# The squared relu of both MLPs is transposed by 32x32 blocks on VectorE and a pass through DRAM instead of by TensorE

## The chip, the core and the metric

The kernel runs on one core of a Trainium2 chip. The metric is the time of one execution on the device in microseconds (us). The engines are PE (TensorE, the matrix engine), DVE (VectorE), ACT (ScalarE), POOL (GpSimd) and SP (SyncE), which here issues nearly all loads. Each engine runs its own instructions in order and waits for the others by semaphores; a DMA is issued by an engine's queue and lands later.

## The reference

A decoder trunk of two layers over 256 rows of 2048 numbers, all in float32. Each layer has a token mixer (differential attention in layer 0, sliding-window attention with sinks in layer 1) and then a dense MLP; around each sub-layer stand a modulation by a condition vector `c` and a layer norm:

```
mod = silu(c) @ w_ada[i] + b_ada[i]          # six vectors: shift, scale, gate for mixer and MLP
h = x * (1 + scale) + shift
y = square(relu(h @ w_up)) @ w_down          # (256 x 2048) @ (2048 x 8192), then (256 x 8192) @ (8192 x 2048)
x = layer_norm(ALPHA * x + (1 + gate) * y)
```

The change touches only `square(relu(...))` of the two MLPs, whose values have to be turned so that the 8192 hidden features lie on the partitions for the second product.

## The kernel before

**Blocks and subtiles.** The work of the products is a row of blocks. A block is 2048 rows of a weight matrix by 512 columns, for all 256 rows of x: 8 subtiles of 256 weight rows, 12 matmuls of 128x128 by 512 each. The 12 come from a split in two: every float32 value is written as hi + lo, both in the rounded type that PE takes, and PE adds hi*hi, hi*lo and lo*hi. ACT makes `w_hi` of a subtile (`split_hi`, line 504), DVE makes `w_lo` in place of the raw weights (`split_lo`, line 866). `w_hi` has 6 slots and `raw` 5 quarters of a block (1 MB each, two subtiles), so ACT may be 6 subtiles ahead of PE, and SP's loads 10. SP issues the loads of a block's four quarters in order, with the tiles of `w_ada` between them (`load_block`, 512 KB each, four slots).

**One MLP.** An MLP has four quarters of the 8192 hidden features. A quarter is four up blocks (512 features each) and four down blocks. In the loop over `b`, the index is i = b % 8, one less than the block's number, so that the blocks with i = 0 to 3 are those that follow an up block and the fourth of these is the first down block. In such a block the chunk of the up block before it is made ready:

- PE's `block_` runs subtiles 0 and 1, waits for the relu and turns the chunk by 8 transposes (`turn_up`, line 1524) into PSUM, and then goes on with subtile 2.
- ACT, after `split_hi(1)`, waits until PE has ended the up block and writes the relu from PSUM to `R` (line 529); after `split_hi(4)` it waits for the transposes and squares them twice, into `SQ` in float32 and into `f_hi` in the rounded type (lines 536, 537).
- DVE, after `split_lo(4)`, waits for that and subtracts `f_hi` from `SQ` into `f_lo` (line 996).

The first down block needs three chunks at its start and the fourth at its subtile 6 (`f_needs`).

**What else is in the loop.** DVE multiplies the tiles of `w_ada` by `c` and adds them up (`ada_tile`, line 894). In MLP 0 six or seven stand in each block, after the splits 0, 1, 3, (4), 5, 6, 7; in MLP 1 one or two, after split 5 (or 1 and 5). In the first four blocks of an MLP DVE also does two instructions of the layer norm's affine after split 7 (lines 1251, 1252). Every two or three blocks of MLP 0 a finished modulation vector is taken out after split 6 (line 925). Order within each engine is fixed by hand: `block_` of each engine names the subtile after which a hook runs. SP, too, is in order: a tile of `w_ada` that has no free slot, because DVE has not added the tile four before it, holds up the weights behind it:

```python
for q in range(Q):
    load_raw(Q * b.n + q, src(q))
    for n in ada:
        if n // 2 == q:
            load_ada(ada_of())
```

Of the kernel before, what the change touches and what calls it, by code (L numbers as in the profile page):

```python
# [8 lines left out]
F32 = mybir.dt.float32  # L9
F32R = mybir.dt.float32r  # L10
BF16 = mybir.dt.bfloat16
ALU = mybir.AluOpType
# [4 lines left out]
P = 128  # L17
D = 2048
S = 256
NT = S // P  # L20
# [36 lines left out]
MASKED = -1e30  # L57

T0_FIRST = 2
T0_B = T0_FIRST + 16 + 4 * QUARTERS  # L60

# [67 lines left out]
class State:  # L129

    def __init__(self):
        self.block = Count()
        self.ada = Count()
        self.t0 = Count()
        self.t1 = Count()
        self.rope = Count()
        self.up = Count()
        self.bc = [0, 0]
        self.bc_units = [0, 0]
        self.h = 0  # L140
        self.affine = 0
        self.steps = 0


def trunk(nc, x_in, c_in, w_ada, b_ada, ln_mix_g, ln_mix_b, ln_mlp_g, ln_mlp_b, w_up, w_down,
          a_w_qkv, a_w_o, a_lambda_q1, a_lambda_k1, a_lambda_q2, a_lambda_k2, a_subln_g,
          b_w_qkv, b_b_qkv, b_sinks, b_w_o, b_b_o, ident_in, mask_in, rope_a_in, rope_b_in, out):
    with ExitStack() as ctx:

        place = [-(-nc.sbuf_base // 32) * 32]  # L150

# [52 lines left out]
        gsub = sb("gsub", [P, 2])  # L204
        R, RR, SQ = work[:, 0], work[:, 1], work[:, 2]


# [99 lines left out]
        v_placed = sem("v_placed")  # L307
        kv_bias_arrived = sem("kv_bias_arrived")

        def bank(c):  # L310
# [184 lines left out]
        def _(act):  # L495
# [35 lines left out]
            def up_square(j):  # L531
# [8 lines left out]
                return run  # L540

            def turned_half(dst, t, scale):

# [216 lines left out]
            def mlp(layer, site, base):  # L760
# [3 lines left out]
                for b in range(8 * QUARTERS - 1):  # L764
# [5 lines left out]
                    if layer == 1 and b == 8 * QUARTERS - 3:  # L770
                        hk[0] = load_last_rows
                    block_(before=up_relu if i < 4 else None, later=(4, up_square(i)) if i < 4 else None, hooks=hk)

# [78 lines left out]
        def _(dve):  # L852
# [115 lines left out]
            def block_(before=None, later=None, n0=0, n1=SUB, ada=(), hooks=None, beside=None, at=2):  # L968
                for n in range(n0, n1):
# [3 lines left out]
                    if beside:  # L973
                        beside(SUB * st.block.n + n)
                    if later and n == 4:
                        later()
                    if hooks and n in hooks:
# [14 lines left out]
            def up_lo(i):  # L992

                def run():
                    dve.wait_ge(t_free[0], st.t0.at(1))
                    dve.tensor_tensor(f_lo[:, 4 * i:4 * i + 4], chunk(SQ), f_hi[:, 4 * i:4 * i + 4].bitcast(F32),  # L996
                                      ALU.subtract).then_inc(f_ready, 1)
                    st.t0.n += 1
                return run

# [384 lines left out]
            def mlp(layer, site, g):  # L1385
# [5 lines left out]
                for b in range(8 * QUARTERS - 1):  # L1391
# [9 lines left out]
                    if b < NCH:  # L1401
                        hooks[7] = affine(site, b)
                    block_(before=(down_last if last else down_add)(i - 4) if i >= 4 else None,
                           later=up_lo(i) if i < 4 else None, ada=mlp_pieces(b, halves), hooks=hooks)

# [109 lines left out]
        def _(pe):  # L1515
# [388 lines left out]
            def turn_up_count():  # L1904
                turn_up()
                st.up.n += 1

            def mlp(layer, site, base):
                block_first(site, base)
                halves, gate_at = MLP_HALVES[layer], MLP_GATE[layer]  # L1910

                def one(i, hooks, last=False):
                    if i < 4:
                        hooks[1] = turn_up_count

# [113 lines left out]
```

## Time and profile before

| what | value |
|---|---|
| time, median of 3 runs (range) | 2239.21 us (2238.89 to 2240.21) |
| the profiled execution: span, first to last instruction | 2237.4 us |
| PE busy | 2177.3 us (97%), 10080 matmuls |
| DVE busy | 1679.0 us (75%) |
| ACT busy | 986.3 us (44%) |
| DMA | 596.41 MB, mean 267 GB/s |
| granted TensorE clock, mean | 0.993 |

The page also cuts the span into 40 slices of 56 us. Each digit is the busy share of an engine in tenths, PEclk the granted clock in tenths of full speed; MLP 0 lies in slices 10 to 21, MLP 1 in 27 to 40:

```profile
PE   6999999999999999999999999999999999999997
DVE  6899989887997887888787888676664555464557
ACT  1134544445433533443444655546434433443442
PEclk9899999999999999999999999999999999999999
DMA  9999898877999999999986643366666666666663
```

The profiled execution is the program on one core. Its page gives the span; the 1.8 us to the median of the runs are what the page does not give apart. Busy times of matmuls overlap, since PE is pipelined: their pitch is read from a timeline, not from their mean. A DMA's time is from its issue to its landing and includes what its queue still had to do before it.

### The profile page before, as it was taken

Reading aid. Unit: us, or ns where it says so; the run is one execution under the profiler, and the core shown is the slowest. Engines: PE = TensorE matmul, PEld = TensorE weight load, DVE = VectorE, ACT = ScalarE, POOL = GpSimd, SP = SyncE. Lnnn points to the kernel's source line nnn. Section 1 sums busy time; section 2 is a strip of 40 time slices with the busy share of each in tenths; the row PEclk is TensorE's granted clock in tenths of the full one; section 3 lists DMA queues with packets and bytes.
Section 4 is the critical chain, followed back from the end, with each engine's and each line's share of the span. In section 5 each row is a group of like instructions: output and inputs, shape, how many; then the busy total and the mean of one; then the engine's idle time right before and its main releaser. Section 6 shows DMA issues by size and latency. Waiting matters only on the chain.

```text
span 2237.4 us, 26047 instructions
## 1 busy us (share of the span) xinstructions
PE 2177.3 (97%) x10080; PEld 1804.8 (81%) x10080; DVE 1679.0 (75%) x1803; ACT 986.3 (44%) x1338; POOL 33.8 (2%) x53
## 2 busy tenths in 40 slices
PE   6999999999999999999999999999999999999997
PEld 6887888878888888888887787778888888888885
DVE  6899989887997887888787888676664555464557
ACT  1134544445433533443444655546434433443442
POOL 0001000000000000000000000000000000000000
PEclk9899999999999999999999999999999999999999
DMA  9999898877999999999986643366666666666663
GB/s 359 385 340 333 321 329 303 295 246 264 364 367 325 344 376 325 329 385 354 322 283 207 191 139 127 120 201 200 224 224 221 208 237 198 215 221 223 221 225 108
DMA packets 262591, 596.41 MB, mean 267 GB/s; under 512 B 13426, under 2 KB 14788, under 8 KB 262468
## 3 DMA queue, kind: packets, MB, share of 16 engines
q1 hardware_dynamic: 254800, 579.45, 74.1%
q10 hardware_dynamic: 7668, 15.30, 2.1%
q8 instruction: 80, 1.31, 0.2%
q14 instruction: 43, 0.35, 0.0%
HBM read 592.60 MB, written 2.10 MB: 266 GB/s over the span
## 4 chain that ended last, share of the span: by engine, by line
PE 88%; DVE 8%; DMA 1%; issue 1%; ACT 1%; SPq 0%; POOL 0%; DVEq 0%; ACTq 0%; POOLq 0%
PE pair L1630 25%; PE pair L1632 25%; PE pair L1631 25%; DVE acc L881 2%; DVE w_lo L866 1%; PE turn L1524 1%; PE pair L1888 1%; PE pair L1890 1%; PE pair L1889 1%; PE pair L1650 1%; PE pair L1652 1%; PE pair L1651 1%; PE turn L1959 1%; DMA y<-in_w_ada_dram 1%; PE turn L1940 1%
## 5 line engine op out<-in xcount | busy, mean ns | idle before, releaser
L866 DVE TENSOR_TENSOR w_lo<-raw,w_hi 128x1024 fp32r<-128x1024 f32 x712 | 852.3, 1220 | 238.0 <-ACT w_hi L504 232.3
L504 ACT ACTIVATE w_hi<-raw 128x1024 fp32r<-128x1024 f32 x712 | 727.2, 1058 | 630.3 <-PE pair L1632 298.5
L1630 PE MATMUL pair<-w_hi,h_hi 128*128 128x512 f32 x1456 | 580.9, 399 | 1.5 <-DVE w_lo L866 0.7
L1632 PE MATMUL pair<-w_hi,h_lo 128*128 128x512 f32 x1456 | 567.9, 390 | 0.0
L1631 PE MATMUL pair<-w_lo,h_hi 128*128 128x512 f32 x1456 | 567.0, 389 | 0.0
L1630 PE MATMUL pair<-w_hi,f_hi 128*128 128x512 f32 x1056 | 413.9, 392 | 0.1
L1632 PE MATMUL pair<-w_hi,f_lo 128*128 128x512 f32 x1056 | 411.2, 389 | 0.0
L1631 PE MATMUL pair<-w_lo,f_hi 128*128 128x512 f32 x1056 | 410.8, 389 | 0.0
L894 DVE SCALAR_TENSOR_TENSOR acc<-ada_w,cvec,acc 128x1024 f32<-128x1024 f32 x300 | 383.9, 1280 | 2.0 <-DVE x L1252 0.9
L1630 PEld LDWEIGHTS pair<-w_hi,h_hi 128*128 128x128 f32 x1456 | 273.5, 188 | 57.8 <-issue 2.3
L1632 PEld LDWEIGHTS pair<-w_hi,h_lo 128*128 128x128 f32 x1456 | 273.2, 188 | 58.1
L1631 PEld LDWEIGHTS pair<-w_lo,h_hi 128*128 128x128 f32 x1456 | 273.7, 188 | 55.7 <-issue 1.2
L1630 PEld LDWEIGHTS pair<-w_hi,f_hi 128*128 128x128 f32 x1056 | 198.2, 188 | 42.1 <-issue 1.0
L1631 PEld LDWEIGHTS pair<-w_lo,f_hi 128*128 128x128 f32 x1056 | 198.3, 188 | 41.6 <-issue 1.0
L1632 PEld LDWEIGHTS pair<-w_hi,f_lo 128*128 128x128 f32 x1056 | 198.2, 188 | 41.5
L529 ACT ACTIVATE work<-pair 128x1024 f32<-128x1024 f32 x32 | 32.9, 1029 | 277.4 <-PE pair L1632 277.4
L1006 DVE TENSOR_TENSOR y<-pair,y 128x1024 f32<-128x1024 f32 x30 | 36.7, 1224 | 112.9 <-PE pair L1632 112.9
L996 DVE TENSOR_TENSOR f_lo<-work,f_hi 128x1024 fp32r<-128x1024 f32 x32 | 39.2, 1226 | 69.5 <-ACT f_hi L537 69.5
L536 ACT ACTIVATE work<-turn 128x1024 f32<-128x1024 f32 x32 | 32.8, 1026 | 75.0 <-PE turn L1524 75.0
L1888 PE MATMUL pair<-w_hi,f_hi 128*128 128x512 f32 x128 | 53.6, 419 | 1.9 <-DVE f_lo L1440 1.9
L1890 PE MATMUL pair<-w_hi,f_lo 128*128 128x512 f32 x128 | 50.1, 391 | 0.0
L1889 PE MATMUL pair<-w_lo,f_hi 128*128 128x512 f32 x128 | 49.9, 390 | 0.0
(186 smaller groups left out, 1648.7 us busy)
## 6 DMA issues: line engine op xcount, KB each, us to landing
ada_w<-in_w_ada_dram SPq DMA_DIRECT2D x320, 512.0 KB, 6.1
raw<-in_w_up_dram SPq DMA_DIRECT2D x128, 1024.0 KB, 5.7
raw<-in_w_down_dram SPq DMA_DIRECT2D x128, 1024.0 KB, 5.3
raw<-in_a_w_qkv_dram SPq DMA_DIRECT2D x48, 1024.0 KB, 7.6
ada_f<-in_w_ada_dram SPq DMA_DIRECT2D x44, 512.0 KB, 11.5
raw<-in_b_w_qkv_dram SPq DMA_DIRECT2D x20, 1024.0 KB, 5.1
raw<-in_a_w_o_dram SPq DMA_DIRECT2D x16, 1024.0 KB, 6.5
raw<-in_b_w_o_dram SPq DMA_DIRECT2D x16, 1024.0 KB, 5.1
```

Source lines behind the costliest of these rows:

```text
L504: act.activation(w_hi[:, (b.n * SUB + n) % SPLITS], raw[:, slot, k:k + 2], ACT.Copy).then_inc(hi_ready, 1)
L866: dve.tensor_tensor(w_lo[:, slot, k:k + 2], raw[:, slot, k:k + 2], w_hi[:, (b.n * SUB + n) % SPLITS].bitcast(F32), ALU.subtract).then_inc( ...
L881: ins = dve.scalar_tensor_tensor(dst, src, cvec[:, n % KT:n % KT + 1], dst, ALU.mult, ALU.add)
L894: ins = dve.scalar_tensor_tensor(acc[:, half], src, cvec[:, kt:kt + 1], acc[:, half], ALU.mult, ALU.add)
L996: dve.tensor_tensor(f_lo[:, 4 * i:4 * i + 4], chunk(SQ), f_hi[:, 4 * i:4 * i + 4].bitcast(F32), ALU.subtract).then_inc(f_ready, 1)
L1006: dve.tensor_tensor(cols(y, j), pair[:, pp], cols(y, j), ALU.add).then_inc(evacuated, 1)
L1630: pe.matmul(o, hi[:, kt, at], w[:, k], start=kt == 0, stop=False)
L1631: pe.matmul(o, hi[:, kt, at], wl[:, k], start=False, stop=False)
L1632: mm = pe.matmul(o, lo[:, kt, at], w[:, k], start=False, stop=kt == KT - 1)
L1888: pe.matmul(o, f_hi[:, kt, at], w[:, k], start=kt == 0, stop=False)
L1889: pe.matmul(o, f_hi[:, kt, at], wl[:, k], start=False, stop=False)
L1890: mm = pe.matmul(o, f_lo[:, kt, at], w[:, k], start=False, stop=kt == KT - 1)
```

## The change

PE transposes nothing in the MLPs any more. For each chunk the turn is made in five steps: ACT writes the relu into `R` and its square into `SQ` in an order of blocks; one DVE instruction transposes every 32x32 block of `SQ` into `RR`; ACT stores `RR` (512 KB) to a DRAM tensor `through`; ACT fetches it back in four DMAs, one for each group of 32 partitions of `R`, in runs of 1 KB, so that the blocks come to the partitions on which they belong; ACT copies `R` into `f_hi` and DVE subtracts into `f_lo`.

Their places: the relu and the square stand after `split_hi(2)` (the relu stood after 1), the DVE transpose after `split_lo(2)`, the store after `split_hi(3)`, the fetches after `split_hi(4)`, the copy into `f_hi` after `split_hi(6)`, `f_lo` after `split_lo(6)` (it stood after 4). The store waits for the transpose, the fetches for the store's landing, the copy for the fetches' landing, all on ACT's queue; a layer norm load that stood at ACT's hook 6 moves to 7. `BY_DMA = (0, 1)` names the MLPs for which this is done. The diff, without its empty lines:

```diff
--- before.py
+++ after.py
@@ -56,8 +56,10 @@
 MASKED = -1e30
+BY_DMA = (0, 1)
 T0_FIRST = 2
-T0_B = T0_FIRST + 16 + 4 * QUARTERS
+T0_B = T0_FIRST + 16 + (0 if 0 in BY_DMA else 4 * QUARTERS)
 CHUNKS = [(0, 0), (0, 1), (1, 0), (1, 1), (0, 2), (1, 2), (0, 3), (1, 3)]
 HALF = 4
@@ -135,6 +137,7 @@
         self.t1 = Count()
         self.rope = Count()
         self.up = Count()
+        self.turned = Count()
         self.bc = [0, 0]
         self.bc_units = [0, 0]
         self.h = 0
@@ -147,6 +150,7 @@
           b_w_qkv, b_b_qkv, b_sinks, b_w_o, b_b_o, ident_in, mask_in, rope_a_in, rope_b_in, out):
     with ExitStack() as ctx:
+        through = nc.dram_tensor("through", (P, NCH, NT * P), F32).ap()
         place = [-(-nc.sbuf_base // 32) * 32]
         def sb(name, shape, dt=F32, at=None):
@@ -203,6 +207,16 @@
         small = sb("small", [P, 2, 8, 4])
         gsub = sb("gsub", [P, 2])
         R, RR, SQ = work[:, 0], work[:, 1], work[:, 2]
+        def up_rows(tile):
+            return tile.rearrange("p t n -> p (t n)")
+        def by_quadrant(tile, j):
+            return tile[:, 4 * j:4 * j + 4].rearrange("p m (t a e) -> p a (m t) e", t=NT, a=4)
+        back = up_rows(R).rearrange("p (a k e) -> p a k e", a=4, e=32)
         flat = y.rearrange("p t d -> p (t d)")
@@ -306,6 +320,11 @@
         vb_ready = sem("vb_ready")
         v_placed = sem("v_placed")
         kv_bias_arrived = sem("kv_bias_arrived")
+        up_squared = sem("up_squared")
+        up_blocks = sem("up_blocks")
+        up_stored = sem("up_stored")
+        up_back = sem("up_back")
+        up_hi_ready = sem("up_hi_ready")
         def bank(c):
@@ -539,6 +558,41 @@
                     st.up.n += 1
                 return run
+            def up_relu_square(b, pp):
+                block_done(b)
+                wait(act, f_ready, st.up.at())
+                act.activation(up_rows(R).rearrange("p (m t n) -> p t m n", m=4, t=NT),
+                               pair[:, pp].rearrange("p t (m n) -> p t m n", m=4), ACT.Relu).then_inc(evacuated, 1)
+                act.wait_ge(evacuated, b + 3)
+                act.activation(up_rows(SQ).rearrange("p (c k e) -> p k c e", c=4, e=32),
+                               up_rows(R).rearrange("p (k c e) -> p k c e", c=4, e=32),
+                               ACT.Square).then_inc(up_squared, 1)
+            def up_store():
+                n = st.turned.n
+                act.wait_ge(up_blocks, n + 1)
+                act.dma_start(through.rearrange("p c e -> p (c e)"), up_rows(RR)).then_inc(up_stored, 16)
+            def up_fetch():
+                n = st.turned.n
+                act.wait_ge(up_stored, 16 * (n + 1))
+                for c in range(4):
+                    act.dma_start(up_rows(R)[32 * c:32 * c + 32].rearrange("p (a e) -> p a e", a=4),
+                                  through[:, c].rearrange("(a p) e -> p a e", a=4)).then_inc(up_back, 16)
+            def up_hi(j):
+                def run():
+                    n = st.turned.n
+                    act.wait_ge(up_back, 64 * (n + 1))
+                    act.activation(by_quadrant(f_hi, j), back, ACT.Copy).then_inc(up_hi_ready, 1)
+                    st.turned.n += 1
+                    st.up.n += 1
+                return run
             def turned_half(dst, t, scale):
                 def run():
@@ -769,6 +823,15 @@
                             hk[0] = load_gate_bias(layer, 5, half)
                     if layer == 1 and b == 8 * QUARTERS - 3:
                         hk[0] = load_last_rows
+                    if layer in BY_DMA:
+                        if i < 4:
+                            affine_at_6 = hk.get(6)
+                            hk[3], hk[4] = up_store, up_fetch
+                            hk[6] = up_hi(i)
+                            if affine_at_6:
+                                hk[7] = affine_at_6
+                        block_(before=up_relu_square if i < 4 else None, hooks=hk, at=2)
+                        continue
                     block_(before=up_relu if i < 4 else None, later=(4, up_square(i)) if i < 4 else None, hooks=hk)
             ln_rows["now"] = (ln_mix_g[0], ln_mix_b[0])
@@ -972,8 +1035,8 @@
                         before(st.block.at(-1), (st.block.n - 1) % 2)
                     if beside:
                         beside(SUB * st.block.n + n)
-                    if later and n == 4:
-                        later()
+                    if later and n == later[0]:
+                        later[1]()
                     if hooks and n in hooks:
                         hooks[n]()
                     for m in ada:
@@ -996,6 +1059,20 @@
                     dve.tensor_tensor(f_lo[:, 4 * i:4 * i + 4], chunk(SQ), f_hi[:, 4 * i:4 * i + 4].bitcast(F32),
                                       ALU.subtract).then_inc(f_ready, 1)
                     st.t0.n += 1
+                return run
+            def up_turn(b, pp):
+                dve.wait_ge(up_squared, st.turned.n + 1)
+                dve.transpose(up_rows(RR), up_rows(SQ)).then_inc(up_blocks, 1)
+            def up_rest(j):
+                def run():
+                    dve.wait_ge(up_hi_ready, st.turned.n + 1)
+                    dve.tensor_tensor(by_quadrant(f_lo, j), back, by_quadrant(f_hi, j).bitcast(F32),
+                                      ALU.subtract).then_inc(f_ready, 1)
+                    st.turned.n += 1
                 return run
             def down_add(j):
@@ -1400,8 +1477,11 @@
                         hooks[5] = known_mlp
                     if b < NCH:
                         hooks[7] = affine(site, b)
+                    if layer in BY_DMA and i < 4:
+                        block_(before=up_turn, later=(6, up_rest(i)), ada=mlp_pieces(b, halves), hooks=hooks)
+                        continue
                     block_(before=(down_last if last else down_add)(i - 4) if i >= 4 else None,
-                           later=up_lo(i) if i < 4 else None, ada=mlp_pieces(b, halves), hooks=hooks)
+                           later=(4, up_lo(i)) if i < 4 else None, ada=mlp_pieces(b, halves), hooks=hooks)
             mlp(0, 1, 0)
@@ -1905,13 +1985,16 @@
                 turn_up()
                 st.up.n += 1
+            def chunk_left():
+                st.up.n += 1
             def mlp(layer, site, base):
                 block_first(site, base)
                 halves, gate_at = MLP_HALVES[layer], MLP_GATE[layer]
                 def one(i, hooks, last=False):
                     if i < 4:
-                        hooks[1] = turn_up_count
+                        hooks[1] = chunk_left if layer in BY_DMA else turn_up_count
                     if last and i == 6:
                         block_tail(f_hi, f_lo, site=(2, None)[layer])
```

## Rows read from the trace of the kernel before

**Rows 1.** The page: busy time of the engines; the last chain, by engine.
```profile
PE 2177.3 (97%) x10080; PEld 1804.8 (81%) x10080; DVE 1679.0 (75%) x1803; ACT 986.3 (44%) x1338; POOL 33.8 (2%) x53
PE 88%; DVE 8%; DMA 1%; issue 1%; ACT 1%; SPq 0%; POOL 0%; DVEq 0%; ACTq 0%; POOLq 0%
```

**Rows 2.** Windows: us, busy (count) per engine, PEclk, DMA share, GB/s.
```profile
522.30:1146.70 624.40, 624.40 (x2845) 517.39 (x2844) 527.34 (x463) 267.11 (x270) 0.00 (x0) 1.00 0.96 345
1500.00:2140.00 640.00, 637.16 (x2879) 526.83 (x2878) 352.38 (x315) 285.46 (x308) 4.20 (x2) 1.00 0.66 217
789.90:812.20 22.30, 22.30 (x104) 18.57 (x103) 22.27 (x21) 8.04 (x8) 0.00 (x0) 1.00 1.04 399
```

**Rows 3.** Timeline in MLP 1: start us, us, engine, line, tiles [idle before, releaser].
```profile
1574.85 0.39 PE L1630 MATMUL pair<-w_hi,h_hi 128*128 128x512 f32 x1
1575.05 1.03 ACT L529 ACTIVATE work<-pair 128x1024 f32<-128x1024 f32 x1 [9.69 <-PE pair L1632]
1580.30 1.03 PE L1524 MATMUL turn<-ident,work 128*128 128x128 f32 x8
1597.70 1.03 ACT L529 ACTIVATE work<-pair 128x1024 f32<-128x1024 f32 x1 [9.66 <-PE pair L1632]
1612.29 1.06 ACT L504 ACTIVATE w_hi<-raw 128x1024 fp32r<-128x1024 f32 x1 [1.59 <-PE pair L1632]
1615.01 1.06 ACT L504 ACTIVATE w_hi<-raw 128x1024 fp32r<-128x1024 f32 x1 [1.66 <-PE pair L1632]
```

**Rows 4.** Groups by line: shapes, count, busy us, mean ns, idle before and releaser.
```profile
L1524 PE MATMUL turn<-ident,work 128*128 128x128 f32 x256 | 33.2, 272 | 0.0
L529 ACT ACTIVATE work<-pair 128x1024 f32<-128x1024 f32 x32 | 32.9, 1029 | 277.4 <-PE pair L1632 277.4
L891 DVE TENSOR_SCALAR acc<-ada_w,cvec 128x1024 f32<-128x1024 f32 x20 | 15.0, 748 | 0.0
L866 DVE TENSOR_TENSOR w_lo<-raw,w_hi 128x1024 fp32r<-128x1024 f32 x712 | 852.3, 1220 | 238.0 <-ACT w_hi L504 232.3 <-POOL y L1511 1.4 <-POOL y L1502 1.4
L894 DVE SCALAR_TENSOR_TENSOR acc<-ada_w,cvec,acc 128x1024 f32<-128x1024 f32 x300 | 383.9, 1280 | 2.0 <-DVE x L1252 0.9 <-DVE gate L937 0.4 <-DVE gate L952 0.4
L1252 DVE TENSOR_TENSOR x<-x,bc 128x1024 f32<-128x1024 f32 x12 | 14.7, 1225 | 0.4
L925 DVE TENSOR_REDUCE mod<-turn 128x8 f32<-128x1024 f32 x8 | 9.8, 1219 | 1.8 <-PE turn L1548 1.8
```

**Rows 5.** Timeline of ACT's queue: first and fifth of eight loads in a row.
```profile
2163.56 0.33 ACTq L604 DMA_DIRECT2D ada_w<-in_ln_mlp_g_dram  x1
...
2165.42 0.45 ACTq L604 DMA_DIRECT2D ada_w<-in_ln_mlp_g_dram  x1
```

**Rows 6.** DMA issues: loads mid-MLP 0 (two); ACT's; MLP 1's; final store; line 350.
```profile
ada_w<-in_w_ada_dram SPq DMA_DIRECT2D x25, 512.0 KB, 6.8
raw<-in_w_up_dram SPq DMA_DIRECT2D x5, 1024.0 KB, 9.6
bc<-in_b_ada_dram ACTq DMA_DIRECT2D x1, 512.0 KB, 8.2
raw<-in_w_down_dram SPq DMA_DIRECT2D x5, 1024.0 KB, 5.0
out_dram<-x SPq DMA_DIRECT2D x8, 256.0 KB, 2.1
DMA to landing us min/median/max: 3.5/6.1/14.5
```

**Rows 7.** Timeline of one block in MLP 0: ACT's relu, two of DVE, SP.
```profile
725.94 1.03 ACT L529 ACTIVATE work<-pair 128x1024 f32<-128x1024 f32 x1 [7.80 <-PE pair L1632]
737.17 1.28 DVE L894 SCALAR_TENSOR_TENSOR acc<-ada_w,cvec,acc 128x1024 f32<-128x1024 f32 x1
738.37 1.22 DVE L866 TENSOR_TENSOR w_lo<-raw,w_hi 128x1024 fp32r<-128x1024 f32 x1
738.85 0.43 SPq L373 DMA_DIRECT2D raw<-in_w_up_dram  x1
```

## The prediction

> **What bounds the kernel now.** I read the page's busy shares first, then the windows of the two MLPs, then the timeline around one transposed chunk, then the groups by line, then the transfers. The page says that TensorE (PE) is busy for 97% of the span and makes up 88% of the chain that ended last [rows 1]. The windows say that the two MLPs are two different places. In both the reader is to see PE busy for nearly all of the window (624.40 of 624.40 us and 637.16 of 640.00 us), at a granted clock of 1.00, which is the 2.4 GHz level. But MLP 0 runs beside a DMA share of 0.96 and 345 GB/s, with a window of 399 GB/s in it, and a DVE that is busy for 527 of 624 us; MLP 1 beside 0.66, 217 GB/s and a DVE busy for 352 of 640 us [rows 2]. So PE is the bound in both, and in MLP 0 the next two bounds stand right behind it.
>
> **What is removed: 28.5 us of PE.** In the steady state ACT's weight split starts every 2.72 us, one subtile of 12 matmuls, so eight subtiles are 21.76 us. The relu of one chunk starts at 1575.05 and that of the next at 1597.70, 22.65 us later; between them lie the eight transposes of line 1524, which start at 1580.30 [rows 3]. A block with a transposed chunk is thus 22.65 - 21.76 = 0.89 us longer. The 256 transposes [rows 4] make 32 chunks, 16 in each MLP: 32 x 0.89 = 28.5 us. Nothing else becomes shorter on PE, so this is the most that the change can give: 2239.2 - 28.5 = 2210.7 us.
>
> **What is added, per chunk.** I count from t = 0, where PE has ended the up block and starts the next; the relu starts at 0.2, as now (1574.85 to 1575.05 [rows 3]).
>
> ACT: relu, squared relu and later the copy into f_hi, three instructions of 128x1024 as before; line 529 took 1029 ns [rows 4], and I price all three so. A permuted view is not in the trace for ACT; from no change to twice as long (1 us more each), I take no change, the row that has the same engine and size. Square waits for relu's own end: done at 2.4.
>
> DVE: one transpose of 32x32 blocks, 128x1024, which the trace does not have. The nearest rows of that size are 748 ns (line 891) and 1220 ns (line 866) [rows 4]; above I allow two passes, 2.44 us. I take 1.2 us, from the rows that read a tensor element by element: done at 3.6. DVE stands at this wait with its third subtile split. Behind it on the queue are the splits 3 to 7, the modulation tiles (line 894) and the next f_lo.
>
> ACT's queue then waits twice: for the blocks, before it issues the store, and for the store to land, before it issues four fetches. Behind the second wait stand the weight splits 5, 6 and 7, and DVE's w_lo, and so PE, wait for those. Four issues in a row on this queue took 2165.42 - 2163.56 = 1.9 us [rows 5].
>
> Store (S) and fetch (F, from the first issue to the last landing) of 512 KB each are the unknowns, since no write to DRAM beside a weight stream and no 1 KB runs are in the trace. For S the bounds are 2.1 us (256 KB of output, written when nothing else moves) and 8.2 us (512 KB on ACT's queue in MLP 0) [rows 6]; a 512 KB load landed in 3.5 us at the shortest and in 6.8 us in the middle of MLP 0, part of that behind a weight load of its own queue [rows 6]. I take 4.5 us in MLP 0 and 3.5 us in MLP 1, where weights land in 5.0 us against 9.6 us [rows 6]. For F the lower bound is 3.5 us, the upper 1.9 + 8.2 = 10 us; I take 6.5 us in MLP 0 (two thirds of the issue time and some 5 us) and 5.5 us in MLP 1.
>
> **MLP 1: the whole saving.** Store issued 3.6, landed 7.1, fetches issued by 9.0, split 5 of ACT to 10.1, w_lo 5 to 11.2; PE wants it at 5 x 2.72 = 13.6. Fetch landed 12.6, f_hi 13.6, and after w_lo 6 (one modulation tile, 13.6 at the latest) f_lo at 14.8; PE wants the last chunk of a quarter at subtile 6, 16.3. w_lo 7 follows by 17, wanted at 19.0. Nothing is late until S + F reaches 10.4: -14.2 us.
>
> **MLP 0: DVE's turn becomes longer than PE's block.** Here a block has six or seven modulation tiles between the splits. A tile takes 1.28 us and holds the queue for 1.20 (737.17 to 738.37 [rows 7]), since the ends overlap; a split takes 1.22 us [rows 4] and by the same overlap 1.15. Store landed 8.1, fetches issued 10.0, split 5 to 11.05, w_lo 5 to 12.2, tile to 13.4, w_lo 6 to 14.6; fetch landed 14.6, f_hi 15.65, f_lo 16.8, tile 18.0, w_lo 7 to 19.15, against 19.04 wanted: 0.1 us late. Then DVE still has three splits (0, 1, 2 of the next block) and three tiles to do before it can take the next transpose: 20.35, 21.5, 22.7, 23.85, 25.05, 26.2. It came to the first transpose at 2.4, so it goes round in 23.8 us, which is 12.8 + S + F. PE's block is 21.76 us, and 22.65 us now. The first chunk of a quarter ends at 19.15 + 2.72 = 21.87, the fourth at 21.87 + 3 x 23.8 = 93.3 us, against 4 x 22.65 = 90.6 us: 2.7 us lost in each of four quarters, 10.7 us. In the first quarter the layer norm's affine stands in three of the rounds (two instructions, line 1252: 1225 ns, so 2.5 us): 7.5 us. In three later rounds a modulation sum does (line 925, 1219 ns, and a small one, 1.4 us): 4.2 us [rows 4]. MLP 0 loses 22.4 us.
>
> A second way round gives the same length. SP issues the weights for subtiles 2 and 3 of the next block only after the modulation tile that follows w_lo 5 is done; now that tile starts at 737.17 and the load goes out at 738.85, 13.1 us after the block's start (0.2 before the relu at 725.94) [rows 7]. With 13.4 + 0.4 and a landing of 9.6 us [rows 6] the split 2, behind which the new relu stands, ends at 24.5. The old relu stood behind split 1 and did not need this load. And the bytes: four weight loads, seven tiles and the two new transfers are 4.19 + 3.67 + 1.05 = 8.91 MB, which at the highest window, 399 GB/s [rows 2], take 22.3 us. So in MLP 0 nothing that I find lets a chunk's block be much shorter than it is, and three things can make it longer.
>
> The Trainium skill ("DMA: Bandwidth & Descriptors", section Bandwidth) puts the limit for transfers between HBM and SBUF at about 358 GB/s per core. By that, MLP 0's 345 GB/s x 624.4 us = 215.4 MB and 16.8 MB more would take 649 us, 24 us more than now, and the sum would be +10 us, an estimate by that page; but the window of 399 GB/s [rows 2] is above it, so I do not bound by it.
>
> **The sum.** The page's execution has a span of 2237.4 us, 1.8 us below the median of the runs, 2239.2, and I leave that difference as it is. -14.2 + 22.4 = +8.2: a span of 2245.6 and a time of 2247.4 us.
>
> **Rivals.**
> A, the transfers are short and all is hidden: faster. It decides at S + F = 9, where DVE's round is 21.8 us, equal to PE's block; the gain begins below 10.2. For it: 3.5 us was seen for 512 KB, and ACT's queue is otherwise nearly empty. Against it: 6.8 and 8.2 us in MLP 0 [rows 6]. At S + F = 9 only the affine's three rounds still cost (17.15 + 3 x 24.3 + 2.72 = 92.8 against 4 x 21.76 = 87.0, 5.7 us): -28.5 + 5.7 = -22.8, 2216 us. The Trainium skill ("DMA: Bandwidth & Descriptors", section Anatomy of one DMA) fits 2.0 us plus bytes at 436 GB/s to one transfer of the gpsimd path, an estimate of 3.2 us for 512 KB, by which this rival would hold; the 3.5 us row agrees, the rows of MLP 0 do not.
>
> B, the stream is full: with S + F = 14.5 (6 and 8.5, both inside the bounds) the round is 27.3 us, w_lo 7 comes at 22.65, the fourth chunk ends at 22.65 + 3 x 27.3 + 2.72 = 107.3, 16.7 us lost per quarter: 66.7 + 11.7 - 14.2 = +64, 2303 us. For it: the DMA share of 0.96 [rows 2]. Against it: a longer block thins the stream out, 8.91 MB in 27 us are 330 GB/s.
>
> C, the two MLPs cancel. Each us of S + F moves a quarter by 4 us and MLP 0 by 16, so from 10.2 to 10.8 the sum lies between -4.6 and +5 us: 2235 to 2244 us.
>
> D, the transposes are not on the path, and taking them away gives nothing: excluded by the 22.65 us spacing [rows 3] and a PE that is all but never idle in the two windows [rows 2].
>
> **How the numbers follow.** A measurement of this kernel cannot tell a difference under 0.2%, 4.5 us, from none. Forecast, S + F from 10.8 to 13, 2244 to 2279 us: 0.44. A, below 10.2: 0.31. C: 0.12. B, above 13: 0.13. So faster 0.31, same 0.12, slower 0.44 + 0.13 = 0.57. The range leaves out the far half of B and the last of A: 2213 to 2288; the forecast's own is 2244 to 2279.
>
> **What would show it.** No line 1524; in MLP 1 relu starts 21.76 us apart and no idle time of PE; in MLP 0 chunk blocks of 23 to 25 us, with PE waiting for w_lo (line 866 of before) at subtile 7 or f_lo, DVE idle at the transposed block and before f_lo, ACT waiting for the store. The transpose at 1.2 us, S near 4.5 and F near 6.5 us. I am wrong if MLP 0 shows 21.8 us blocks (A), if MLP 1 stalls too, or if the transpose or ACT's permuted views are 1 us longer, which adds 1 us to every round, some 12 us.

## The result and the profile after

The changed kernel takes 2330.7 us (median of 4 runs, 2320.6 to 2338.0), the one before 2239.6 us beside it: a ratio of 1.040, 95% interval 1.039 to 1.042. It is slower, as forecast, but by 91 us where 8 were forecast, and it lies outside the range. The profiled run took 2338.0 us with a span of 2336.2 us, 98.8 us more than the span before; the account below is made with these two spans.

The page of the changed kernel: busy time and instructions, the last chain by engine and by line.

```profile
PE 2193.6 (94%) x9824; PEld 1801.7 (77%) x9824; DVE 1718.8 (74%) x1835; ACT 997.4 (43%) x1338; POOL 33.8 (1%) x53
PE 68%; DVE 12%; DMA 12%; ACT 3%; issue 3%; ACTq 1%; SPq 0%; POOL 0%; DVEq 0%; POOLq 0%
PE pair L1710 19%; PE pair L1712 18%; PE pair L1711 18%; DMA work<-through 6%; DMA through<-work 4%; DVE w_lo L929 2%; DVE acc L957 2%; DVE acc L944 1%; ACTq L583 1%; PE pair L1968 1%; PE pair L1970 1%; PE pair L1969 1%; DVE work L1067 1%; PE pair L1730 1%; PE pair L1732 1%
```

PE has 256 instructions fewer, and yet is busy for longer (2193.6 against 2177.3 us). Its share of the chain fell from 88% [rows 1] to 68%; the two new transfers hold 6% and 4%, which were not there before.

The windows of the two MLPs (columns as in [rows 2]).

```profile
523.00:1200.00 677.00, 610.60 (x2564) 493.47 (x2562) 511.36 (x449) 250.73 (x249) 0.00 (x0) 0.95 0.93 320
1640.00:2280.00 640.00, 636.01 (x2792) 523.40 (x2792) 379.62 (x325) 285.48 (x281) 0.00 (x0) 1.00 0.77 249
```

In MLP 0 PE is idle for 66 of 677 us and its clock is 0.95; in [rows 2] it was never idle. In MLP 1 PE is busy nearly throughout, as before, beside 249 GB/s in place of 217.

ACT in MLP 1, one chunk: relu, store, fetches, copy into f_hi, next relu.

```profile
1659.07 1.03 ACT L565 ACTIVATE work<-pair 128x1024 f32<-128x1024 f32 x1 [3.15 <-PE pair L1712]
1662.50 0.34 ACTq L576 DMA_DIRECT2D through<-work  x1
1666.96 1.76 ACTq L583 DMA_DIRECT2D work<-through  x4
1672.27 1.06 ACT L591 ACTIVATE f_hi<-work 128x1024 fp32r<-128x1024 f32 x1 [1.43 <-DMA work<-through]
1680.83 1.03 ACT L565 ACTIVATE work<-pair 128x1024 f32<-128x1024 f32 x1 [3.71 <-PE pair L1712]
```

The relus stand 21.76 us apart, where [rows 3] had 22.65; 10 of the 12 spacings inside a quarter of the chunks are so, the other two 21.96 and 24.40 us.

The same in MLP 0.

```profile
762.59 1.03 ACT L565 ACTIVATE work<-pair 128x1024 f32<-128x1024 f32 x1 [5.39 <-PE pair L1712]
766.02 0.34 ACTq L576 DMA_DIRECT2D through<-work  x1
771.84 2.26 ACTq L583 DMA_DIRECT2D work<-through  x4
783.89 1.06 ACT L591 ACTIVATE f_hi<-work 128x1024 fp32r<-128x1024 f32 x1 [7.68 <-DMA work<-through]
794.11 1.03 ACT L565 ACTIVATE work<-pair 128x1024 f32<-128x1024 f32 x1 [5.38 <-PE pair L1712]
```

Here the relus are 31.5 us apart. S is the time from the store's issue to the first fetch's (771.84 - 766.02 = 5.8 us), F from there to the copy into f_hi (783.89 - 771.84 = 12.1 us); in MLP 1 the chunk above had 4.5 and 5.3 us. The chain of waits through this round (start, length, what it was; the issues of the fetch and pieces of 0.02 us are left out):

```profile
762.59 1.03 ACT work L565
763.65 1.08 ACT work L568
764.75 1.26 DVE work L1067
766.02 5.79 DMA through<-work
773.64 10.22 DMA work<-through
783.89 1.06 ACT f_hi L591
784.97 0.04 DVE f_lo L1073
785.01 1.11 issue
786.12 1.28 DVE acc L957
787.39 1.15 DVE w_lo L929
788.59 0.79 PE pair L1710
```

The chain runs through the store, the fetches, f_hi, f_lo, one modulation tile and the last weight split to PE's subtile 7. PE's timeline there shows the idle time and what follows it.

```profile
788.59 0.79 PE L1710 MATMUL pair<-w_hi,h_hi 128*128 128x512 f32 x1 [6.28 <-DVE w_lo L929]
789.18 0.63 PE L1711 MATMUL pair<-w_lo,h_hi 128*128 128x512 f32 x1
789.61 0.63 PE L1712 MATMUL pair<-w_hi,h_lo 128*128 128x512 f32 x1
```

PE had waited 6.28 us, and starts the matmuls behind the first 0.43 us apart, where a subtile's twelve in 2.72 us are 0.227 us each. The window of these twelve matmuls shows a granted clock of 0.50, the 1.2 GHz level:

```profile
788.59:793.87 5.28, 5.28 (x12) 4.12 (x13) 5.28 (x5) 0.14 (x1) 0.00 (x0) 0.50 0.97 355
```

PE's waits in MLP 0 (523 to 1262 us; total, times, longest) are

```profile
PE pair L1710 <- DVE w_lo L929: 60.5, 22, 6.3
PE pair L1710 <- DVE f_lo L1073: 16.7, 4, 5.8
```

77 us in all. The four waits for `f_lo` stand in the fourth block of each quarter. Some 155 matmuls start at the wider pitch (155 x 0.20 = 31 us).

The groups of the new instructions (columns as in [rows 4]).

```profile
L1067 DVE STREAM_TRANSPOSE work<-work 128x1024 f32<-128x1024 f32 x32 | 39.8, 1244 | 70.4 <-ACT work L568 70.4
L1073 DVE TENSOR_TENSOR f_lo<-work,f_hi 128x1024 fp32r<-128x1024 f32 x32 | 39.2, 1225 | 96.9 <-ACT f_hi L591 96.9
L568 ACT ACTIVATE work<-work 128x1024 f32<-128x1024 f32 x32 | 34.0, 1061 | 1.0
L591 ACT ACTIVATE f_hi<-work 128x1024 fp32r<-128x1024 f32 x32 | 33.9, 1060 | 144.4 <-DMA work<-through 144.4
```

The instructions themselves are cheap; the idle time in front of the copy (144.4 us, for the fetches) and of f_lo (96.9 us, for that copy) is not. The new transfers in MLP 0 (count, KB each, median us from issue to landing):

```profile
through<-work ACTq DMA_DIRECT2D x16, 512.0 KB, 5.9
work<-through ACTq DMA_DIRECT2D x64, 128.0 KB, 6.7
```

and in MLP 1:

```profile
through<-work ACTq DMA_DIRECT2D x16, 512.0 KB, 3.0
work<-through ACTq DMA_DIRECT2D x64, 128.0 KB, 5.4
```

Over all chunks S and F are 5.7 and 9.7 us in MLP 0 (means; S from 2.7 to 7.6, F from 4.9 to 12.1) and 3.4 and 7.5 us in MLP 1.

Where the 98.8 us of span lie, by the first and last relu of the two traces: from the first relu of MLP 0 to the first of MLP 1 +105.7 us, from that to the last relu -8.0 us, ahead and behind +1.1 us.

### The profile page after: what moved, and what is told of

It reads as the page before. It is cut to its first block, busy times and chain, and to the rows that moved or that the text cites. A ratio compares the mean times of both kernels' runs of the same rounds, so it can differ in the third digit from the quotient of the medians.

```text
span 2336.2 us, 25663 instructions
## 1 busy us (share of the span) xinstructions
PE 2193.6 (94%) x9824; PEld 1801.7 (77%) x9824; DVE 1718.8 (74%) x1835; ACT 997.4 (43%) x1338; POOL 33.8 (1%) x53
## 4 chain that ended last, share of the span: by engine, by line
PE 68%; DVE 12%; DMA 12%; ACT 3%; issue 3%; ACTq 1%; SPq 0%; POOL 0%; DVEq 0%; POOLq 0%
PE pair L1710 19%; PE pair L1712 18%; PE pair L1711 18%; DMA work<-through 6%; DMA through<-work 4%; DVE w_lo L929 2%; DVE acc L957 2%; DVE acc L944 1%; ACTq L583 1%; PE pair L1968 1%; PE pair L1970 1%; PE pair L1969 1%; DVE work L1067 1%; PE pair L1730 1%; PE pair L1732 1%
## 5 line engine op out<-in xcount | busy, mean ns | idle before, releaser
L1710 PE MATMUL pair<-w_hi,h_hi 128*128 128x512 f32 x1456 | 592.5, 407 | 58.3 <-DVE w_lo L929 57.6
L1711 PE MATMUL pair<-w_lo,h_hi 128*128 128x512 f32 x1456 | 577.8, 397 | 0.0
L1712 PE MATMUL pair<-w_hi,h_lo 128*128 128x512 f32 x1456 | 577.0, 396 | 0.0
L1711 PE MATMUL pair<-w_lo,f_hi 128*128 128x512 f32 x1056 | 414.2, 392 | 0.0
L1710 PEld LDWEIGHTS pair<-w_hi,h_hi 128*128 128x128 f32 x1456 | 279.5, 192 | 127.7 <-DVE w_lo L929 68.9
L1712 PEld LDWEIGHTS pair<-w_hi,h_lo 128*128 128x128 f32 x1456 | 279.7, 192 | 60.8
L1711 PEld LDWEIGHTS pair<-w_lo,h_hi 128*128 128x128 f32 x1456 | 279.8, 192 | 57.4 <-issue 1.2
L1073 DVE TENSOR_TENSOR f_lo<-work,f_hi 128x1024 fp32r<-128x1024 f32 x32 | 39.2, 1225 | 96.9 <-ACT f_hi L591 96.9
L591 ACT ACTIVATE f_hi<-work 128x1024 fp32r<-128x1024 f32 x32 | 33.9, 1060 | 144.4 <-DMA work<-through 144.4
L1067 DVE STREAM_TRANSPOSE work<-work 128x1024 f32<-128x1024 f32 x32 | 39.8, 1244 | 70.4 <-ACT work L568 70.4
```

The source lines that it names most:

```text
L591: act.activation(by_quadrant(f_hi, j), back, ACT.Copy).then_inc(up_hi_ready, 1)
L1067: dve.transpose(up_rows(RR), up_rows(SQ)).then_inc(up_blocks, 1)
L1073: dve.tensor_tensor(by_quadrant(f_lo, j), back, by_quadrant(f_hi, j).bitcast(F32), ALU.subtract).then_inc(f_ready, 1)
L1710: pe.matmul(o, hi[:, kt, at], w[:, k], start=kt == 0, stop=False)
L1711: pe.matmul(o, hi[:, kt, at], wl[:, k], start=False, stop=False)
L1712: mm = pe.matmul(o, lo[:, kt, at], w[:, k], start=False, stop=kt == KT - 1)
```

## The experiments

"Round" is the mean distance of two transposed chunks inside a quarter of MLP 0, twelve distances where nothing else is said; 29.5 us in the changed kernel.

**Is it the transit?** `e2_no_transit` leaves out the store and the fetches; f_hi and f_lo are made of the transposed blocks where they lie, which puts wrong elements into them.

```diff
-                act.dma_start(through.rearrange("p c e -> p (c e)"), up_rows(RR)).then_inc(up_stored, 16)
-                act.wait_ge(up_stored, 16 * (n + 1))
-                for c in range(4):
-                    act.dma_start(up_rows(R)[32 * c:32 * c + 32]...
-                    act.wait_ge(up_back, 64 * (n + 1))
...
-        back = up_rows(R).rearrange("p (a k e) -> p a k e", a=4, e=32)
+        back = up_rows(RR).rearrange("p (a k e) -> p a k e", a=4, e=32)
```

> Both MLPs as in the changed kernel, but the store and the four fetches are left out, and f_hi and f_lo are made from the transposed blocks as they lie, so the chunk stays in the wrong order over the partitions. Theory (DVE's round in MLP 0 is 12.8 us + S + F, and the time is lost because S + F is some 16 us there): without S and F the round is far below PE's 21.76 us, every chunk block is 21.8 us in both MLPs, time 2211 to 2216 us. Rival (the new places of relu, transpose and f_lo, with the weights that SP issues late, hold the block up by themselves): chunk blocks of MLP 0 stay over 23 us and the time over 2235 us.

2211.3 us, ratio 0.988 (0.986 to 0.989): the most that the change could give was worked out as 2210.7. The window of MLP 0:

```profile
523.00:1200.00 677.00, 675.15 (x3002) 557.65 (x3001) 594.13 (x523) 296.45 (x293) 0.00 (x0) 1.00 0.93 339
```

PE is all but never idle in MLP 0, and its rounds are 21.76 to 23.53 us. The transpose on DVE, the permuted views and the places of the work in the queues cost nothing by themselves; all of the loss, some 119 us, comes with the store and the fetches. By the two traces MLP 0 of the changed kernel is 119 us longer than here: 88 us of it lie in the twelve rounds, 31 us in the four stretches from a quarter's fourth transpose to the next first one.

**Does MLP 1 alone win?** `e1_second_only` changes MLP 1 only.

```diff
-BY_DMA = (0, 1)
+BY_DMA = (1,)
```

> BY_DMA = (1,): MLP 0 as before, MLP 1 as in the changed kernel. Theory (the loss is all in MLP 0): MLP 1 keeps what the trace of the changed kernel shows, 11 of 12 chunk spacings at 21.76 us, less 1 to 2.6 us of waiting for the fourth chunk of each quarter, so 7 to 9 us are won: 2230 to 2233 us. Rival (part of the loss in the second layer comes from the first one's): no gain or a loss here, 2238 us or more.

2234.4 us (median of 10 runs, 2228.7 to 2243.0), ratio 0.998 (0.997 to 1.000). The direction is as expected, the size is not: 4 us in place of 7 to 9, about what can be told from none here. (Of the spacings that the expectation goes by, 10 were at 21.76 us and not 11, and not every quarter had a wait.) Why its runs lie so far apart stays open. With `after` it puts the loss into MLP 0.

**The form of the fetch.** `e3_one_fetch` loads the chunk by one DMA of 128 rows of 4 KB; the elements are then in the wrong order.

```diff
-                for c in range(4):
-                    act.dma_start(up_rows(R)[32 * c:32 * c + 32].rearrange("p (a e) -> p a e", a=4),
-                                  through[:, c].rearrange("(a p) e -> p a e", a=4)).then_inc(up_back, 16)
+                act.dma_start(up_rows(R), through.rearrange("p c e -> p (c e)")).then_inc(up_back, 16)
...
```

(The copy's wait then counts one landing in place of four, here and in `e10_one_short`.)

> Both MLPs as changed, but the four fetches in runs of 1 KB to 32 partitions each are one load of 128 rows of 4 KB, the same 512 KB, so the blocks come back to where they were (the chunk stays in the wrong order). Theory A (F is long because of the short runs and the four issues): F falls from 10.7 us to about S, 5.5 us, the round to 24 us, time 2250 to 2275 us. Theory B (F is long because the stream of weights is full): F stays over 8.5 us and the time over 2300 us.

2277.5 us, ratio 1.017 (1.014 to 1.020): 53 us less than the changed kernel, 2.5 us above the expected range. F fell to 6.6 us in MLP 0 (from a mean of 9.7; the 10.7 of the expectation was too high) and to 5.7 us in MLP 1, S stayed at 5.9 and 3.4, the round is 26.2 us. Its transfers in MLP 0:

```profile
through<-work ACTq DMA_DIRECT2D x16, 512.0 KB, 6.1
work<-through ACTq DMA_DIRECT2D x16, 512.0 KB, 6.9
```

So 53 of the 119 us were the form of the fetch. Two kernels part its two differences; each F below is a mean of 16 chunks of one profiled execution. `e9_four_long` has four fetches into 32 partitions, of 4 KB runs (wrong order):

```diff
-                                  through[:, c].rearrange("(a p) e -> p a e", a=4)).then_inc(up_back, 16)
+                                  through[32 * c:32 * c + 32]).then_inc(up_back, 16)
```

> Both MLPs as changed, four fetches to 32 partitions each as there, but each partition's 4 KB come in one run (the chunk stays in the wrong order). Theory A (the runs of 1 KB make F long): F falls from 9.7 us in MLP 0 and 7.5 in MLP 1 to what one load of 4 KB rows took, 6.6 and 5.7 us, plus at most the 1.4 us by which the fourth issue comes later; time 2275 to 2295 us. Theory B (four loads of 32 partitions make it long): F stays over 9 and 7.2 us and the time over 2315 us.

2320.6 us, ratio 1.036 (1.034 to 1.038), F 9.0 and 7.6 us, round 28.9 us. Its runs, 2315.9 and 2325.3 us, lie among those of the changed kernel. `e10_one_short` has one fetch into 128 partitions, each of four 1 KB runs (wrong order):

```diff
...
+                act.dma_start(up_rows(R).rearrange("p (a e) -> p a e", a=4),
+                              through.rearrange("p c e -> (p c) e").rearrange("(a p) e -> p a e", a=4)).then_inc(up_back, 16)
...
```

> Both MLPs as changed, one fetch for all 128 partitions, each with four runs of 1 KB (the chunk comes back in a wrong order). Theory A (runs of 1 KB): F stays over 8.5 us in MLP 0, less the 1.4 us of issue, and the time over 2305 us. Theory B (four loads of 32 partitions): F comes to 6.6 and 5.7 us and the time to 2275 to 2285 us.

2292.0 us, ratio 1.023 (1.021 to 1.025), F 7.4 and 5.7 us, round 26.9 us. The four loads in place of one cost 2.3 to 2.4 us of F in MLP 0 (9.7 - 7.4, 9.0 - 6.6) and 1.8 to 1.9 in MLP 1; the short runs cost 0.7 to 0.8 us in MLP 0 and nothing in MLP 1. The two add up. Why four loads into 32 partitions land later than one into 128 was not parted by a run. In the trace of e9 the fourth load is issued 1.4 us after the first (mean, MLP 0), which could be the larger part of the 2.4 us; it then lands 7.5 us after its own issue, where the one load of e3, of four times the bytes, took 6.6 us.

**The stream and DVE's tiles.** `e5_narrow_loads` loads only 64 of the 1024 columns of MLP 0's modulation tiles; DVE works on whole tiles as before, on what lies in the slots.

```diff
-                sp.dma_start(ada_w[:, a.n % ADA_SLOTS], src).then_inc(ada_arrived[a.n % ADA_SLOTS], 16)
+                wide = 64 if st.narrow else ADA_W
+                sp.dma_start(ada_w[:, a.n % ADA_SLOTS, 0:wide], src[:, 0:wide]).then_inc(ada_arrived[a.n % ADA_SLOTS], 16)
...
```

> Both MLPs as changed; in MLP 0 only 64 of the 1024 columns of each modulation tile are loaded (the rest is stale and the sums are wrong), DVE's work is unchanged. Theory (S and F are long because the stream is nearly full): S + F falls to what MLP 1 shows, 10 to 11 us, the round to 23.5 us, time 2240 to 2260 us. Rival (F is long by its own form): S + F stays at 15 us and more, time over 2310 us.

2269.8 us, ratio 1.014 (1.011 to 1.017), between what the theory and the rival gave. S fell from 5.7 to 2.9 us, F only from 9.7 to 8.9, the round to 25.6 us. Its transfers in MLP 0:

```profile
through<-work ACTq DMA_DIRECT2D x16, 512.0 KB, 2.6
work<-through ACTq DMA_DIRECT2D x64, 128.0 KB, 6.1
```

The stream makes the store late (5.9 against 2.6 us), and the fetch by 0.8 us only: F is long mostly by its form. `e4_narrow_tiles` loads whole tiles and lets DVE work on 8 of their 1024 columns in MLP 0.

```diff
-                src = ada_w[:, a.n % ADA_SLOTS]
+                wide = 8 if st.narrow else ADA_W
+                src = ada_w[:, a.n % ADA_SLOTS, 0:wide]
+                dst = acc[:, half, 0:wide]
...
```

> Both MLPs as changed; in MLP 0 the modulation tiles are still loaded whole, but DVE multiplies and adds only 8 of their 1024 columns (the rest of that sum is left out). Theory (DVE's round): four tiles of 1.2 us stand in the part of the round after F, so it falls by 4.4 us and more, to some 24 us, and the time to 2255 to 2275 us. Rival (PE waits for weights or for the full stream, not for DVE): within 15 us of the changed kernel's 2331 us.

2301.7 us, ratio 1.028 (1.025 to 1.031): 29 us less, where 56 to 76 were expected. The round is 26.5 us at S 6.8 and F 8.7. DVE at a transpose (timeline) shows why:

```profile
775.96 1.25 DVE L1069 STREAM_TRANSPOSE work<-work 128x1024 f32<-128x1024 f32 x1 [1.55 <-ACT work L569]
```

At the end of nine of the twelve rounds DVE now waits for the squared relu, 1.4 to 3.0 us (here 1.55), so its own turn no longer closes the round. It closes through PE: relu to transposed 3.4 us, S, F, f_hi to PE's start 4.7 less one tile of 1.2, and subtile 7 until the next relu 2.9 to 5.5 us, so 9.8 to 12.4 + S + F. The prediction's way round through DVE and this one are about equally long in the changed kernel.

**Is it the clock?** `e6_filler` gives PE 20 matmuls more, whose result nobody reads, behind subtile 6 of each chunk block of MLP 0, to fill the idle time.

```diff
+                def fill():
+                    for _ in range(20):
+                        pe.matmul(turn[:, 0, 0:NC], h_hi[:, 0, 0:P], h_hi[:, 0:2].rearrange("p k s -> p (k s)"),
+                                  start=True, stop=True)
...
+                        if layer == 0:
+                            hooks[6] = fill
```

> Both MLPs as changed; in MLP 0 PE gets 20 matmuls of 128x512 (4.5 us) whose results nobody reads, after subtile 6 of each block with a chunk, where it stands idle for 3 to 6.7 us. Theory (DVE's round sets the block; PE's slow subtile after the gap lies inside it): time within 12 us of 2331 us, either way, though the granted clock of MLP 0 goes back towards 1.00. Rival (the granted clock, 0.85 to 0.94 after the gaps, is what costs): some 155 matmuls at half speed are 31 us, time 2295 to 2310 us.

2344.5 us, ratio 1.047 (1.044 to 1.050). The window of MLP 0:

```profile
523.00:1200.00 677.00, 649.83 (x2826) 530.48 (x2825) 507.93 (x446) 250.35 (x247) 0.00 (x0) 0.98 0.92 319
```

The clock rose from 0.95 to 0.98, and the rounds became only 0.5 us shorter (29.0). So in a round most of the lost clock lies beside DVE's turn, which ends nearly as late: in five of the changed kernel's twelve rounds DVE waited for the squared relu, and there only 0.6 to 0.7 us (3.5 us in all), as at the end of the round above:

```profile
796.26 1.25 DVE L1067 STREAM_TRANSPOSE work<-work 128x1024 f32<-128x1024 f32 x1 [0.74 <-ACT work L568]
```

The time is 14 us above the changed kernel's, a little past the 12 us of the theory. In the two traces the twelve rounds are 6 us shorter together, and the four stretches after a quarter's fourth transpose 14 us longer: there PE waits ahead of subtile 6 already and the filler comes after the wait (20 x 0.23 = 4.5 us).

So the filler leaves the slow matmuls of the fourth blocks where they are, and the price of the clock there was not tested by a run. The trace of the changed kernel bears on it:

```profile
847.13 0.77 PE L1710 MATMUL pair<-w_hi,f_hi 128*128 128x512 f32 x1 [5.83 <-DVE f_lo L1073]
```

Behind this wait the granted clock is 0.50 until 851.96 us, and PE does not wait again in the down blocks that follow, so nothing hides the wider pitch. It is so in three of the four quarters, some 7 us together.

**Later waits.** `e7_late_second` changes MLP 1 only, but asks for the fetch one split later and for f_hi and f_lo in the next block; the fourth chunk of a quarter, whose result is wanted at once, goes by PE as before.

```diff
-                            hk[3], hk[4] = up_store, up_fetch
-                            hk[6] = up_hi(i)
...
+                        if i:
+                            hk[1] = up_hi(i - 1)
+                        if i < 3:
+                            hk[3], hk[5] = up_store, up_fetch
+                            block_(before=up_relu_square, hooks=hk, at=2)
+                        else:
+                            block_(before=up_relu, later=(4, up_square(i)), hooks=hk, at=2)
...
```

> MLP 1 alone, three of four chunks by DRAM and the fourth of each quarter by PE as before; the fetch is issued after split 5 and the copy into f_hi and f_lo stand in the next block, after split 1, so that no engine waits for a transfer that is still under way. Theory: 12 chunks save 0.89 us each and the fourth no longer waits, 10.7 us: 2228 to 2230 us. Rival (the waits in MLP 1 cost nothing beyond what PE's eight transposes cost): no faster than with all four chunks by DRAM, 2232 us.

2228.5 us, ratio 0.995 (0.994 to 0.997): 10.3 us faster than before, where twelve chunks at 0.89 us give 10.7. `e8_late_both` does the same in both MLPs (`BY_DMA = (0, 1)`).

> The same late waits in both MLPs. Theory (the round with S and F in it is what costs): S and F leave DVE's round, chunk blocks in MLP 0 come to 21.8 to 22.7 us, time 2215 to 2230 us. Rival (the stream is full, 8.91 MB a block, or the weights come late): blocks in MLP 0 stay at 24 us and more, time 2240 us or more.

2228.7 us, ratio 0.995 (0.994 to 0.997). The 91 us of loss are gone, but MLP 0 wins nothing (1006.9 us from its first relu to that of MLP 1, as before): its eight rounds are 21.9 to 25.3 us, mean 23.8. So the time is what the theory gave, the rounds nearer to the rival. No run parts the two things that changed here, the later waits and the fourth chunk by PE; by e2's account above, the rounds held 88 us of the loss and the fourth blocks 31. The window of MLP 0, and ACT's waits in it (total, times, longest):

```profile
523.00:1200.00 677.00, 670.09 (x2982) 550.08 (x2980) 579.35 (x508) 293.45 (x290) 0.00 (x0) 1.00 0.98 353
```

```profile
ACT w_hi L523 <- DMA raw<-in_w_down_dram: 132.7, 54, 6.7
ACT w_hi L523 <- PE pair L1718: 79.5, 36, 7.5
ACT w_hi L523 <- DMA raw<-in_w_up_dram: 68.9, 27, 6.3
ACT f_hi L592 <- DMA work<-through: 44.8, 12, 5.6
```

ACT waits most for weights, and F, whose end now stands in the next block, is 11.4 us. `e12_late_narrow` takes e5's edit into this kernel, to see whether the stream is what holds it.

> This is the kernel with late waits in both MLPs; in MLP 0 the modulation tiles are loaded 64 of 1024 columns wide (one sixteenth of their bytes), while DVE's tile instructions stay as they are, so the modulation's values are not computed. Open: why in the version with late waits the rounds of MLP 0 stay near 24 us (21.9 to 25.3), no shorter than those of the kernel before. Theory (the stream is full: DMA share 0.98, 353 GB/s, weights and fetches landing late): with the tiles' bytes out of the stream all twelve rounds come to 21.8 to 22.6 us and the time falls to 2208 to 2219 us. Rival (the order of the work, that is DVE's splits, tiles and affine, or the late waits themselves): rounds still 23.3 to 25 us, time 2223 to 2231 us.

2218.7 us, ratio 0.990 (0.989 to 0.992), at the upper edge of what the full stream would give. The window:

```profile
523.00:1200.00 677.00, 677.00 (x3028) 560.00 (x3027) 586.01 (x517) 299.16 (x293) 0.00 (x0) 1.00 0.69 220
```

Four of the eight rounds are 21.76 or 21.77 us, the mean is 22.4 us, and 8 x (23.8 - 22.4) = 11 us is what the time fell by. So with the waits out of the way it is the DMA stream that keeps MLP 0 from its saving. The Trainium skill ("DMA: Bandwidth & Descriptors", section Bandwidth) has about 358 GB/s per core as the limit between HBM and SBUF, beside 425 GB/s measured for one large load with one core alone; the 353 GB/s at a share of 0.98 over e8's 677 us agree with the first, while 399 GB/s over 22 us [rows 2], a window whose share reads 1.04, were above it.

`e11_late_not_first` is `e8_late_both` with the first quarter of MLP 0, where the affine stands, left as it was before the change.

```diff
+def late(layer, b):
+    return layer in BY_DMA and (layer == 1 or b >= 8)
...
```

> The late waits in MLP 1 and in quarters 1 to 3 of MLP 0; quarter 0 of MLP 0, where the affine stands in DVE's round, is as before the change. In the kernel with late waits in both MLPs quarter 0 took 184.9 us from its first transpose to the next quarter's, the later ones 179.1 and 180.1 us, against 180.4 us before. Theory (the round decides, and only the affine's quarter loses): 4.5 us better than with late waits in both, 2223 to 2226 us. Rival (a quarter's gain is taken back between the quarters, in the stream): 2228 us, the same.

2226.0 us, ratio 0.994 (0.992 to 0.995): 14 us faster than before and 105 us faster than the changed kernel. It has the lowest median of the versions here that compute the whole of the reference, but its interval overlaps that of e8, and in its profiled run (2228.5 us, the slowest of five) MLP 0 takes 1006.8 us, as in e8. So theory and rival stay undecided.

## Why the prediction was wrong in size

**Right.** PE's saving: 28.5 us and 2210.7 us by the sum, 2211.3 us in e2. The transpose, 1.2 us, took 1244 ns; ACT's permuted views, priced like plain ones, 1060 and 1061 ns against the 1029 of line 529 [rows 4]. MLP 1 at 21.76 us a block. The loss wholly in MLP 0, with the waits where they were put: ACT at the store, DVE ahead of f_lo, PE at subtile 7.

**Right in form.** A round in MLP 0 was predicted as 12.8 + S + F, and 1.0 us more on average for affine and modulation (7.5 + 4.2 over the twelve rounds): 13.8 + S + F. The measured round less S + F is 14.1 us in the changed kernel, 13.9 in e5, 13.7 in e3 and e10, 14.2 in e9, at S + F from 11.8 to 15.4 us. That it also closes through PE's slow subtile 7 was not seen; DVE's 3.5 us of waiting for the squared relu, 0.3 us a round, are the difference between 13.8 and 14.1.

**The step that failed** is the size of the two transfers: "For S ... I take 4.5 us in MLP 0", "I take 6.5 us in MLP 0 ... and 5.5 us in MLP 1" for F. They were 5.7, 9.7 and 7.5 us. S + F in MLP 0 was 15.4 in place of 11.0; at the prediction's own 16 us for each us that is 70 us. (Measured, each us is about 18: MLP 0 is 54 us shorter in e3 at 2.9 us less of S + F, and 64 us shorter in e5 at 3.6 us less.) In MLP 1 S + F was 10.9, past the 10.4 from which something is late, so 8.0 of 14.2 us came: three of its four quarters are 1.0, 2.0 and 2.6 us longer than in e2, with waits of PE of up to 1.5 us for an f_lo and 1.7 us for a w_lo, while in e3, with F at 5.7, they are as long as in e2. Together 70 + 6 of the 91 us by which the predicted span was short.

F was priced like one 512 KB load plus two thirds of its issue time. The upper bound in the text, 10 us, was the good one: four loads in place of one cost 2.3 us, the short runs 0.7 to 0.8 us.

**Rival B** (2303 us, S + F = 14.5) was the nearest. The argument against it, that a longer block thins the stream out, did not hold: the stream fell from 345 [rows 2] to 320 GB/s, but its share only from 0.96 to 0.93, and S was 5.7 us; only taking bytes away (e5) brought S to 2.9 us. The price is then multiplied by the loop, which is why the range missed: it held only half of B, and one us of transfer moves the kernel by 16 to 18. B itself fell 28 us short.

**The second way round**, through SP's late weights, did not show by itself: with the same places and no transit (e2) the rounds are 21.76 to 23.53 us. The third, the bytes, did, but only once the waits were out of the way (e8 against e12). The estimate of +10 us by the figure of the Trainium skill ("DMA: Bandwidth & Descriptors", section Bandwidth) speaks of this bound; it was not the one that decided.

**Not foreseen at all:** the lower clock after PE's idle time, 31 us of slower matmuls, which the prediction put at nothing. In a round it adds little: 0.3 us by DVE's waits, 0.5 us by e6. In the fourth blocks the trace shows some 7 us that nothing hides, argued and not tested by a run. With 3.5 us in the rounds that makes some 10 of the 15 us that S and F leave open; the rest, a few us, is not accounted for.

## What to carry to other kernels

Before an operation goes by way of DRAM, ask which in-order queue waits for the round trip and what stands behind that wait: here each us of it cost some 18 us, because weight splits stood behind it in all 16 chunks of MLP 0. The same transfers, for three chunks of four, cost nothing once the waits stood in the next block, and saved about 0.9 us a chunk where the stream was light (e7, e8). Load one chunk by one DMA over all 128 partitions where the layout allows it, and price transfers in a full stream by their upper bounds.

## What was not expected of the hardware

- Four loads of 128 KB into 32 partitions each took 9.0 us from the first issue to the use, one load of the same 512 KB into 128 partitions 6.6 us (MLP 0); in the lighter stream of MLP 1 7.6 and 5.7 us.
- A 512 KB store took 5.9 us from issue to landing beside 320 GB/s and 2.6 us beside 211 GB/s; a chunk's four fetches took 9.7 and 8.9 us from the first issue to the use.
- After PE idled for 6.28 us its granted clock was 0.50, the 1.2 GHz level, and twelve matmuls started 0.43 us apart, in place of 0.227.
- A 32x32 block transpose of 128x1024 fp32 on DVE took 1244 ns.
